# A four-layer decoder step: two transfers on another queue, another order of tiles at the layer's edge, weight loads held back

## What was changed

The issue of `s1` and `cvo` moves from SyncE's program to ScalarE's, `cvo` directly behind its convolution. In blocks 2 to 7 the first half of the convolution comes after three GLU tiles and not after two, and `s1` comes behind the fifth. The output projection takes the sample tile first and then tiles 0 to 3, and what follows of norms and GLU goes in that order. At the start the second and third block of weights wait for the squares of x's tile 1 and tile 3, and the sample's states are loaded behind the second weight block.

```diff
     def conv(l, c, h):
         ...
+        w.append(("cvo", l, c, h))
         if h == 1:
             w.append(("convs", l, c))
     def stack(l, c, h):
         w.append(("stack", l, c, h))
-        if c:
-            w.append(("cvo", l, c - 1, h))
...
                 w.append(("glu", l, c, ti))
-                if ti == 1:
+                if ti == 2:
                     conv(l, c - 2, 0)
                     stack(l, c - 1, 0)
-                if ti == 3:
+                if ti == 4:
                     w.append(("s1", l, c))
-                if ti == 4:
                     conv(l, c - 2, 1)
                     stack(l, c - 1, 1)
...
-        for ti in TI:
+        for ti in (4, 0, 1, 2, 3):
             for j in range(NCH):
                 ...
-            if ti >= 2:
-                glus(ti - 2)
-        for ti in (3, 4):
+            if 0 < ti < 4:
+                glus((4, 0, 1)[ti - 1])
+        for ti in (2, 3):
             settle(0)
             drip(8)
             glus(ti)
...
# in scalar(e), taken out of sync(e):
+            elif k == "s1":
+                ...
+                for q in range(4):
+                    a.e.dma_start(out=S23[:, c, q * ABP:(q + 1) * ABP], in_=buf[q * 32:(q + 1) * 32, :].rearrange("p (b x) -> p b x", b=4)).then_inc(
+                        row_ok[c % 2].sem, row_ok[c % 2].tick((l, c), 16))
+            elif k == "cvo":
+                _, l, c, h = s
+                for hh in range(2):
+                    a.wait_ge(stk_ok[hh], (l, c))
+                for q in (2 * h, 2 * h + 1):
+                    a.wait_ge(A["conv_out"], (l, c, q))
+                    a.e.dma_start(out=rows4(S23, c)[q * 32:(q + 1) * 32, :, :], in_=tmpQ.bufs[q][:, :]).then_inc(
+                        conv_in_place[q].sem, conv_in_place[q].tick((l, c, q), 16))
...
# in gpsimd(e):
+        first = {wname[("a", 0, 1)]: (0, 1, NCH - 1), wname[("a", 0, 2)]: (0, 3, NCH - 1)}
-        after = {wname[("a", 0, 0)]: 0}
+        after = {wname[("a", 0, 1)]: 0}
...
+            if i in first:
+                p.wait_ge(A["xsq"], first[i])
```

More of the change, by code:

```diff
@@ L305, in order_of_work @@
         conv(l, 7, 0)
-        w.append(("cvo", l, 7, 0))
         shorts(l, 0, "q3")
         conv(l, 7, 1)
-        w.append(("cvo", l, 7, 1))
         shorts(l, 0, "q0 q1 p4 q4")
@@ L688, in tensor @@
                 _, l, ti, j = s
-                if ti == 0 and j == 0:
+                if ti == 4 and j == 0:
                     ring[0] = 6
@@ L697, in tensor @@
                 if c == 0:
-                    bank(s[:3], (A["xrs"], (lx, ti, 0)), 6 + ti % 2)
+                    bank(s[:3], (A["xrs"], (lx, ti, 0)), 6 + (ti % 2 if ti < 4 else 1))
                 if lx == 0 and ti == 0 and c == 0:
@@ L794, in scalar @@
                     a.wait_ge(psum_full, ("ones", l, 4, NCH - 1))
+                    a.wait_ge(psum_full, ("ones", l, 3, NCH - 1))
                 if c or l:
@@ L803, in scalar @@
                     A["conv_sq"].sem, A["conv_sq"].tick(s))
+            elif k == "s1":
+                _, l, c = s
+                a.wait_ge(Dv["glu"], ("glu", l, c, 3))
+                if c == 0:
+                    a.wait_ge(Dv["xn"], (l, 3, NCH - 1))
+                    a.wait_ge(A["xsq"], (l, 3, NCH - 1))
+                    if l:
+                        for u in range(4 * NCH - NHOME, 4 * NCH):
+                            a.wait_ge(x_stored[u % NHOME], (l, u))
+                if c >= 2:
+                    a.wait_ge(row_ok[c % 2], (l, c - 2))
+                elif l:
+                    a.wait_ge(row_ok[c % 2], (l - 1, 6 + c))
+                buf = ab[abn(l, "a", c)]
+                for q in range(4):
[9 more added lines that the diff above has]
+                        conv_in_place[q].sem, conv_in_place[q].tick((l, c, q), 16))
             elif k == "convs":
@@ L891, in scalar @@
                 a.wait_ge(prev)
-                if lx and ti == 0 and c < 4:
+                if lx and ti == 4 and c < 4:
                     for qq in range(4):
@@ L964, in vector @@
                         v.wait_ge(slab_out["ap"], l - 1)
-                        v.wait_ge(slab_out["as"], l - 1)
                     stt(out=aslabp[:, c, ti * 8:(ti + 1) * 8], in0=g[:, 504:512], scalar=1.0, in1=bv[:, 504:512], op0=ALU.add, op1=ALU.mult)
@@ L970, in vector @@
                         v.wait_ge(Dv["st2"], l)
+                        if l:
+                            v.wait_ge(slab_out["as"], l - 1)
                     gs, bs_ = g[:, 0:NSTOK], bv[:, 0:NSTOK]
@@ L1107, in vector @@
                 v.wait_ge(Dv["colv"], lx)
-                if lx and c == 0 and ti == 0:
+                if lx and c == 0 and ti == 4:
                     v.wait_ge(psum_full, ("uu", "ub", lx - 1, NCH - 1, 4))
@@ L1156, in stat @@
             if l:
-                v.wait_ge(psum_full, ("out", l - 1, 4, NCH - 1))
+                v.wait_ge(psum_full, ("out", l - 1, 3, NCH - 1))
             ins = tc(out=st, in_=sq[:, 0:n])
@@ L1349, in sync @@
                 dma(out=nao_d.ap()[l, :, :], in_=sca_d.ap()[l, :, :]).then_inc(old_out.sem, old_out.tick(l, 16))
[L1350 to L1366, removed]
             elif k == "stack":
@@ L1372, in sync @@
                 elif l:
-                    sp.wait_ge(psum_full, ("out", l - 1, 4, NCH - 1))
+                    sp.wait_ge(psum_full, ("out", l - 1, 3, NCH - 1))
                 for g_ in range(8 * h, 8 * h + 8):
@@ L1378, in sync @@
                     dma(out=stk[:, g_, :], in_=src).then_inc(stk_ok[h].sem, stk_ok[h].tick((l, c), 16))
[L1379 to L1386, removed]
             elif k == "sq" and 0 < s[1] < DEPTH and s[2] < 4:
```

## The computation

```python
xn = rms_norm(x, norm_g)
a = a_val * sigmoid(a_gate)                              # "glu"
a_out = silu(layer_norm(causal_dwconv(a, past, w_conv_a) + b)) * silu(z_a)   # width 31: "conv", "za"
c_out = gb * causal_dwconv(gc * hc, past, w_conv_c) * silu(z_c)              # width 3: "cp", "cq"
b_out = u * (w_s @ layer_norm(v) + b_s) * silu(z_b)      # "v", "ub"
m = g0 * (a_out @ w_proj_a) + g1 * (b_out @ w_proj_b) + g2 * (c_out @ w_proj_c)
x = x + m @ w_out                                        # "out"
```

## The kernel as it stood

| | |
|---|---|
| time, median of 3 | 4421.65 us |
| the profiled execution | 4413.04 us, span of its slowest core 4411.4 us |
| PE busy | 4156.9 us (94%) |
| DVE busy | 2297.4 us (52%) |
| ACT busy | 1398.9 us (32%) |
| granted TensorE clock, mean | 0.981 to 0.983 |
| chain that ended last | PE 77%, SPq 6%, DMA 6%, DVE 6%, issue 3%, ACT 2% |

### One profiled run, no edit

The page is one execution under the profiler, slowest core; times in us unless marked ns, Lnnn a source line. Parts: engine busy times, 40 slices in busy tenths (PEclk is TensorE's granted clock), DMA queues, the critical chain, the costliest instruction groups (busy, mean ns, idle before and its releaser), DMA issues.

```text
span 4411.4 us, 74826 instructions; the slowest of 8 cores (4395.4 to 4411.5 us)
## 1 busy us (share of the span) xinstructions
PE 4156.9 (94%) x26721; PEld 1951.1 (44%) x27136; DVE 2297.4 (52%) x4328; ACT 1398.9 (32%) x2495; POOL 184.5 (4%) x244
## 2 busy tenths in 40 slices
PE   5989999999889999999988999999997899999998
PEld 2444444444334444444433444444443344444444
DVE  2565464454467445455446735545444672654545
ACT  4344112512334311242234531233233352123323
POOL 1000000000000000000000000000000000000000
PEclk8999999999999999999999999999999999999999
DMA  9923222334892222222579122223268723122224
GB/s 183 218 65 56 26 39 45 48 53 82 196 225 55 36 39 43 39 37 50 115 206 211 33 29 39 43 39 67 32 164 187 172 39 39 23 42 37 53 39 146
DMA packets 358202, 363.35 MB, mean 82 GB/s; under 512 B 24656, under 2 KB 313552, under 8 KB 357072
## 3 DMA queue, kind: packets, MB, share of 16 engines
q0 software_dynamic: 197120, 160.45, 25.3%
q1 hardware_dynamic: 160720, 198.11, 15.9%
HBM read 379.67 MB, written 45.91 MB: 96 GB/s over the span
## 4 chain that ended last, share of the span: by engine, by line
PE 77%; SPq 6%; DMA 6%; DVE 6%; issue 3%; ACT 2%; DVEq 0%; ACTq 0%
PE bank L578 68%; PE bank L670 5%; DMA mbuf<-S 4%; SPq L1378 3%; SPq L1365 1%; DVE S L1023 1%; DVE tmpD L1012 1%; PE bank L602 1%; PE bank L728 1%; SPq L1322 1%; PE bank L616 1%; PE bank L703 1%; DVE xn L1111 1%; DVE tmpD L1016 0%; SPq L1334 0%
## 5 line engine op out<-in xcount | busy, mean ns | idle before, releaser
L578 PE MATMUL bank<-xn,wring 128*128 128x512 bf16 (+1 forms) x15025 | 2825.3, 343 | 56.3 <-ACT tmpA L859 21.1
L578 PEld LDWEIGHTS bank<-xn,wring 128*128 128x128 bf16 x15360 | 1303.3, 98 | 1526.7 <-issue 110.6
L578 PE MATMUL bank<-S,wring 128*128 128x512 bf16 (+1 forms) x3480 | 695.0, 341 | 10.9 <-ACT tmpD L846 8.7
L865 ACT ACTIVATE tmpA<-bank,colh 128x512 f32<-128x512 f32 (+1 forms) x480 | 291.6, 612 | 987.0 <-PE bank L578 744.6
L578 PEld LDWEIGHTS bank<-S,wring 128*128 128x128 bf16 x3520 | 302.2, 98 | 342.4 <-issue 11.9
L1043 DVE SCALAR_TENSOR_TENSOR tmpA<-tmpA,bank 128x512 f32<-128x512 f32 (+1 forms) x320 | 190.1, 594 | 487.8 <-PE bank L578 459.8
L1290 POOL DMA_DIRECT2D wring<-w_in x152 | 133.9, 887 | 3268.8 <-PE bank L578 2741.9
L1039 DVE SCALAR_TENSOR_TENSOR mbuf<-tmpA,bank 128x512 bf16<-128x512 f32 (+1 forms) x160 | 94.4, 594 | 318.8 <-PE bank L578 317.3
L578 PE MATMUL bank<-mbuf,wring 128*128 128x512 bf16 (+1 forms) x1263 | 250.6, 342 | 1.3
L670 PE MATMUL bank<-wring,xn 128*32 128x512 bf16 x4096 | 231.3, 380 | 0.0
L1046 DVE TENSOR_TENSOR mbuf<-tmpA,mbuf 128x512 bf16<-128x512 f32 (+1 forms) x320 | 191.6, 599 | 33.7 <-DVE tmpA L1043 0.5
(11 more groups left out here) (109 smaller groups left out, 2860.9 us busy)
## 6 DMA issues: line engine op xcount, KB each, us to landing
mbuf<-S SPq DMA_DIRECT2D x512, 130.2 KB, 5.3
wring<-w_in POOLq DMA_DIRECT2D x56, 1024.0 KB, 9.8
wring<-w_in POOLq DMA_DIRECT2D x96, 512.0 KB, 9.9
xsc<-S SPq DMA_DIRECT2D x72, 256.0 KB, 9.1
S<-xsc SPq DMA_DIRECT2D x72, 256.0 KB, 9.3
S<-ab SPq DMA_DIRECT2D x128, 131.0 KB, 6.1
S<-tmpQ SPq DMA_DIRECT2D x128, 128.0 KB, 4.7
S<-x SPq DMA_DIRECT2D x48, 256.0 KB, 15.8
```

The costliest lines, as they stand in the source:

```text
L578: ins = mm(b[:, 0:n], lhsT=W[:, k, col0:col0 + 128], rhs=rhs[k], start=(k == 0), stop=(k == NCH - 1))
L865: act(out=g[:, 0:n], in_=banks[s][:, 0:n], func=AF.Tanh, bias=colh[:, l % 2, j, br:br + 1], scale=0.5).then_inc(A["gate"].sem, A["gate"].t ...
```

## Expected

TensorE was taken to bound the kernel nearly everywhere, leaving only its gaps to win: 40 + 21 + 12 + 8 - 8 = 73 us, about 60 after overlap, giving 4362 us, range 4325 to 4405 us.

## On the chip

The edit cost 0.87% of the run time.

The changed kernel takes 1.0087 times the time of the kernel before (95% interval 1.0058 to 1.0116), that is about 38 us more on 4421.65 us. Its four executions took 4456.84, 4463.16, 4548.86 and 4564.76 us; in the last two, one die or both ran at a lower clock, and the times and ratios given here leave such executions out.

A forecast was written before the change was run, and what follows sets the result against it.

The forecast's parts named there:

- ScalarE is busy 21 of 50 us and can take 6 us more: Queue: eight of a block's 24 issues move from SyncE to ScalarE, said to have room for their 6 us.
- Half of the 82 us of stack waits comes back: Convolution stacks: of PE's 82.3 us of waits half return, 40 us, as DMA engines already 0.96 to 0.98 busy keep landing time.
- The third GLU tile covers 3.5 us: Third GLU tile ahead of the first convolution covers 3.5 us of its stack wait, counted within the 40 us.
- The edge and the start: Three layer edges: 7 us each, 21 us, from tile 3 last; start: 8 us, from x coming sooner.
- 21 + 12 + 8 - 8 = 33 us: Edges 21 us, clock 12 us, start 8 us, less 8 us waiting for VectorE's last merge product in four layers.
- The 12 us for the clock: Layer edges: low granted clock costs about 12 us at one; shorter gaps return a third, three times 4 us.
- The way to slower that was named: ScalarE stalls on second-half stacks before issuing a convolution's result; gates back up 2 us for 24 blocks, 4440 us; slower 0.07.

## Review

### Why the prediction was wrong

The prediction was 4362 us, 60 us faster; the kernel became 0.87% slower (interval 0.58 to 1.16%).

**The main cause.** ScalarE runs its program in order, and four transfers that regroup the GLU rows (the rows' transfers, `s1`) were placed in it just ahead of the activations of the convolution's second half. In one block of layer 1 their four issues hold it for 4.14 us, and from the second half's matmuls to the sample's part of the convolution it takes 14.25 us where it took 9.85. The GLU gates stand behind that. PE has filled its eight banks by then and waits, over the whole kernel 29.7 us for gates (0.7 before) and 14.6 us behind VectorE's bias work (0.9 before). With these transfers alone issued by SyncE again the kernel took 0.9991 of the time before. With their issues left on ScalarE, but moved to where it waits 6 us for VectorE anyway, it took 1.0001. Both take away the loss of 0.87%.

**"ScalarE is busy 21 of 50 us and can take 6 us more": the step that failed.** The prediction put the cost of the issues on ScalarE at nothing, and the runs put that of the rows' issues at 0.96% (1.0087 against 0.9991), some 42 us. An average share says that there is room, not where. ScalarE is on a loop here: PE fills a bank, ScalarE and VectorE empty it, PE needs it again. In the block looked at, PE had 10.3 us of matmuls to run before while that loop took 9.85 us, with nothing to spare: it already waited 0.28 us at its end. After the change the loop is 4.4 us longer and PE's work, with a third GLU tile in it, 2.0 us longer; PE waits 2.64 us. Three to four microseconds of issues in the gap of the loop cost nothing that can be measured. The transfers that put the convolution's results back (`cvo`) show the same from the other side: they are as many issues, stand behind the activations that make them, and cost nothing measurable (0.9991 with them on ScalarE and the rows' on SyncE, 0.999 with both on SyncE).

**"Half of the 82 us of stack waits comes back": wrong in sign.** The stacks waited 100.5 us. The wait for the first block's stacks did fall, from 34.2 to 22.3 us over the four layers, but that for the second block's rose from 9.9 to 50.0 us; with the rows' transfers alone back on SyncE it was 27.4 us. What SyncE's queue was freed of didn't make these stacks land sooner. (The size of that relief was rough as well: the issues of a block were read as 0.7 to 0.8 us each, 17 to 19 us for 24, where the two lines they were read from give 0.83 and 0.87; over the whole trace the median is 0.6 us.) The rows now run beside the stacks and not in line with them. The Trainium skill says of this, in DMA: Bandwidth & Descriptors, section Issuing engines are not separate DMA queues, that transfers started by different engines interleave on the same 16 DMA engines and that starting them from several engines saves only the sequencer's time. The trace agrees: the rows' transfers took 7.5 us each to land, by the median, where they took 6.0, and the time saved on SyncE was paid on ScalarE. Why the stacks of the second block come that much later is not shown. It wasn't what decided: with the rows at the later place in ScalarE's program the stacks still waited 102.3 us, and the loss was gone.

**"The third GLU tile covers 3.5 us": wrong for the kernel's time.** With SyncE issuing everything, the kernel with three GLU tiles ahead of the convolution's first half and two between the halves takes 0.999 of the time before, and the one with two and three, as before, 0.9938: the new split costs some 23 us. PE's waits don't account for it. In the convolution stretches of one profiled execution each, by the median of eight cores, PE waits 85 us with the new split and 83 us without, while the stretches take 606 and 581 us and the granted clock in them is 0.88 and 0.93. So the price goes with the clock; what lowered the clock is not shown.

**The edge and the start: right in direction, the edge too large.** The sample tile first and the held-back loads, alone on the kernel before, gave 0.9938, 27 us less. The forecast for these parts was 21 + 12 + 8 - 8 = 33 us. The start is well sized: the first convolution starts 9.5 us sooner (8 forecast). So is the loss: the sample's output waits 8.3 us for VectorE's last product (8 forecast). The three edges, forecast at 21 + 12 - 8 = 25 us, gave about 10 in the changed kernel, from one layer's last convolution matmul to the next layer's first. The wait for the norm's squares fell from 76.0 to 36.0 us, but beside the 8.3 us PE now waits 8.2 us for the normed x, 1.4 before. The 12 us for the clock also counted PE's idle time: at 0.83 and 0.93 the 33.9 and 43.6 us of busy time lose about 9 us, an estimate from the same rows. What came back of it was not measured by itself.

**The way to slower that was named** had ScalarE stalling for the stacks before it could issue the results, 2 us a block and 4440 us in all. The engine was right, the transfers were not: the results cost nothing measurable, and the rows' issues, which need no stall to do harm, cost it all. The chance of 0.07 for slower was too small for a change that puts new work into the program of an engine inside PE's bank loop.

In the sum, by the ratios of four kernels that lead from the one before to the changed one: edges and start -0.62%, split +0.52%, results on ScalarE +0.01%, rows on ScalarE ahead of the second half +0.96%; together +0.87%. Each is the price of a part on top of the ones named before it.

### What to carry to other kernels

Before a transfer's issue is moved to a compute engine, look at the timeline of that engine for the instruction that comes next behind it, and ask who waits for that one; the engine's busy share doesn't answer this. If the issue must be there, put it where the engine waits for another anyway: here the same four issues a block cost 0.9% of the kernel in one place and nothing that can be measured some entries further on. And where a change has several parts, price each against its own gap: a 27 us gain was hidden under a 65 us loss.

### What the runs showed that was not expected

- Two parts of the change seem to act on each other. With SyncE issuing everything, three GLU tiles ahead of the first half and two between the halves cost 0.5%. With ScalarE issuing rows and results, the kernel with that split and the rows behind the fifth tile took 1.0087 of the time before, and the one with two and three tiles and the rows behind the fourth 1.0219, with intervals that overlap. A likely reason, argued from one block: with the split PE has 12.3 us of work behind the second half and not 10.3, which hides part of the four issues. The queue alone on the kernel before cost most of all, 4513.79 against 4421.97 us.
- Issue times on ScalarE's queue aren't constant: in the changed kernel one transfer of rows took 0.55 to 2.30 us to issue (median 0.69), one of results 0.55 to 2.05 (median 0.62). Four rows together took 2.62 to 4.18 us in most blocks looked at, and 5.58 us in one with the rows issued later.
- More waiting in one group need not mean a longer kernel. PE's stack waits were 82.3 us before, 100.5 after and 102.3 with the rows issued later, and the times were 1, 1.0087 and 1.0001. All of PE's waits together were 213, 257 and 209 us in these three profiles, and they go with the spans, 4411, 4455 and 4411 us.
